# VectorE's order in the seven-product chunks: the products are read out first, the weight sums of the next chunk come second

### What is the reference?

```python
def swiglu(h, w_gate_up, w_down):
    g, u = jnp.split(h @ w_gate_up, 2, axis=-1)
    return (jax.nn.silu(g) * u) @ w_down
```

### Which lines change?

The call of `weight_sums` for the next chunk moves from the top of the chunk's loop to behind the wait for `prods_read`, so behind the readout of the chunk's own products and ahead of the scaling and of the product of gate and up. Nothing else differs; the instructions are the same in kind and number.

```diff
--- before.py
+++ after.py
@@ -1976,8 +1976,6 @@
 
                     def out(f, i):
                         return gu[:, par, :, f * S + i * P:f * S + (i + 1) * P]
-                    if c + 1 < N_CH:
-                        weight_sums(c + 1, nth)
                     dve.wait_ge(gate_full, t.count.get("up_full", 0) + 1)
                     then(dve.tensor_copy(u2, prod(bA, 0)))
                     tt(out(0, 0), u2, prod(bD, 0), ALU.add)
@@ -1990,6 +1988,8 @@
                     tt(out(1, 0), u4, prod(bC, 1), ALU.add)
                     tt(out(0, 1), u3, prod(bC, 0), ALU.add).then_inc(prods_read, 1)
                     dve.wait_ge(prods_read, t.up("prods_read"))
+                    if c + 1 < N_CH:
+                        weight_sums(c + 1, nth)
                     if alpha is None:
                         if c == 0:
                             scale_cols(4)
```

### Where does the old version spend its time?

The page is one execution under the profiler, slowest core; times in us unless marked ns, Lnnn a source line. Parts: engine busy times, 40 slices in busy tenths (PEclk is TensorE's granted clock), DMA queues, the critical chain, the costliest instruction groups (busy, mean ns, idle before and its releaser), DMA issues.

```text
span 2940.0 us, 80210 instructions
## 1 busy us (share of the span) xinstructions
PE 2798.7 (95%) x37718; PEld 2267.9 (77%) x37718; DVE 958.4 (33%) x1644; ACT 347.1 (12%) x717; POOL 18.5 (1%) x28
## 2 busy tenths in 40 slices
PE   8899998999899999999989999889999999999997
PEld 5677775677777676777657766579999998999997
DVE  1444444454644316444364343430000000000001
ACT  1210022100100103001330002410000000000000
POOL 1000000000000000000000000000000000000000
PEclk9999999999999999999999999999999999999999
DMA  7234313544434333354243443289999999999995
GB/s 220 101 129 164 137 58 121 214 142 163 151 131 171 132 142 129 130 173 144 99 152 112 168 144 113 101 304 358 352 367 358 359 367 351 366 353 353 365 365 182
DMA packets 438725, 620.43 MB, mean 211 GB/s; under 512 B 10678, under 2 KB 358076, under 8 KB 438364
## 3 DMA queue, kind: packets, MB, share of 16 engines
q1 hardware_dynamic: 435504, 606.14, 60.5%
q0 software_dynamic: 2400, 10.09, 1.1%
q10 hardware_dynamic: 588, 0.63, 0.1%
HBM read 615.77 MB, written 1.05 MB: 210 GB/s over the span
## 4 chain that ended last, share of the span: by engine, by line
PE 80%; DVE 10%; DMA 6%; issue 2%; ACT 2%; SPq 1%; DVEq 0%; ACTq 0%
PE ps L1755 20%; PE ps L1023 12%; PE ps L1182 12%; PE ps L1771 10%; PE ps L1110 9%; PE ps L1034 8%; DMA ring<-in_ffn_w_down 6%; PE ps L1672 2%; PE ps L1732 1%; PE ps L1705 1%; DVE arena L1906 1%; DVE arena L1904 1%; DVE ring L1905 1%; DVE arena L1907 1%; DVE arena L2059 1%
## 5 line engine op out<-in xcount | busy, mean ns | idle before, releaser
L1755 PE MATMUL ps<-arena,ring 128*64 128x96 f32 x10752 | 465.6, 246 | 9.2 <-issue 8.3
L1755 PEld LDWEIGHTS ps<-arena,ring 128*64 128x64 f32 x10752 | 453.3, 137 | 17.5 <-issue 16.3
L1110 PE MATMUL ps<-ring,arena 128*128 128x512 f32 x880 | 390.3, 597 | 0.0
L1023 PE MATMUL ps<-xT,ring 128*128 128x256 f32 (+2 forms) x1664 | 364.9, 380 | 2.5 <-DMA ring<-in_fox_w_in 1.5
L1023 PEld LDWEIGHTS ps<-xT,ring 128*128 128x128 f32 (+2 forms) x1664 | 313.1, 188 | 56.2 <-issue 8.4
L2585 DVE TENSOR_TENSOR arena<-arena,ps 128x192 f32<-128x192 f32 x112 | 39.6, 354 | 882.4 <-ACT arena L894 882.4
L1110 PEld LDWEIGHTS ps<-ring,arena 128*128 128x128 f32 x880 | 163.2, 190 | 193.2 <-issue 193.1
L1771 PE MATMUL ps<-arena,ring 128*64 128x96 f32 x5376 | 242.8, 246 | 10.9 <-issue 10.9
L1771 PEld LDWEIGHTS ps<-arena,ring 128*64 128x64 f32 x5376 | 232.1, 137 | 12.3 <-issue 12.3
L1182 PEld LDWEIGHTS ps<-xT,ring 128*64 128x64 f32 x2816 | 158.6, 140 | 54.7 <-issue 54.7
L1182 PE MATMUL ps<-xT,ring 128*64 128x128 f32 x2816 | 168.4, 279 | 24.5 <-DVE arena L1991 18.5
(11 more groups left out here) (443 smaller groups left out, 2297.5 us busy)
## 6 DMA issues: line engine op xcount, KB each, us to landing
ring<-in_ffn_w_gate_up SPq DMA_DIRECT2D x88, 1024.0 KB, 7.3
ring<-in_moe_w_gate SPq DMA_DIRECT2D x84, 1024.0 KB, 10.1
ring<-in_moe_w_up SPq DMA_DIRECT2D x84, 1024.0 KB, 12.6
ring<-in_moe_w_down SPq DMA_DIRECT2D x84, 1024.0 KB, 8.0
ring<-in_ffn_w_down SPq DMA_DIRECT2D x55, 1024.0 KB, 11.0
arena<-in_moe_w_gate SPq DMA_DIRECT2D x28, 1024.0 KB, 10.2
arena<-in_moe_w_up SPq DMA_DIRECT2D x28, 1024.0 KB, 12.5
arena<-in_moe_w_down SPq DMA_DIRECT2D x28, 1024.0 KB, 8.2
```

The costliest lines, as they stand in the source:

```text
L1023: ins = pe.matmul(o, lhsT=w[:, k, c0:c0 + m], rhs=rhs[:, k, :], start=(k == 0), stop=(k == kt - 1))
L1110: return pe.matmul(ps[:, 4 + 2 * i + h, :], lhsT=h_par[:, s * S + i * P:s * S + (i + 1) * P], rhs=w[:, s, h * 512:(h + 1) * 512], start=(c ...
L1755: ins = pe.matmul(ps[h, par, c0:c0 + CAP], lhsT=w[:, k, s * P + h.start:s * P + h.stop], rhs=xe[:, k, :], start=(k == 0), stop=(k == KD - 1))
```

### How long did it take before?

| what | value |
|---|---|
| time, median of 3 runs | 2942.74 us (2942.22 to 2945.31) |
| time of the profiled execution | 2941.75 us |
| its span | 2940.0 us |
| TensorE matmul busy | 2798.7 us (95%) |
| VectorE busy | 958.4 us (33%) |
| ScalarE busy | 347.1 us (12%) |
| granted TensorE clock, mean | 0.99 |
| chain that ended last, TensorE | 80% |
| chain that ended last, VectorE | 10% |
| chain that ended last, DMA | 6% |

### Did it help?

Change in run time: -0.33%.

| | before | after |
|---|---|---|
| time, median of 22 runs each | 2942.9 us (2937.95 to 2950.82) | 2932.79 us (2928.84 to 2952.4) |
| profiled execution, time | 2941.75 us | 2930.9 us |
| profiled execution, span | 2940.0 us | 2929.1 us |
| chain that ended last: TensorE, VectorE, DMA | 80%, 10%, 6% | 91%, 6%, 0% |

The ratio of the times is 0.9967, with a 95% interval of 0.9959 to 0.9975: 9.7 us less by the ratio, between 7.4 and 12.1 us.

The account below looks back on a forecast made before the run. TensorE was taken to bound the seven-product chunks, except for short stops awaiting VectorE's readout. Gain of 17.3 us less 6 us in chunk 1 makes 11.3 us, so 2931.5 us, range 2926 to 2938.

Parts of the forecast that it names:

- The gain from the stops: TensorE's waits for VectorE's readout ahead of chunks' products: all vanish except about 1.2 us ahead of chunk 1, gaining about 17.3 us.
- The price in chunk 1: Third product of chunk 1 waits for later weight sums: 1.4 us stall, perhaps 1.5, in four blocks, costing 6 us.
- The product of gate and up: In chunk 1's price: comes 5 us later but is needed only after a further set of products, costing nothing.
- The strongest way to a loss: Late transfers stall half of 36 later chunks by 1 us: about 2949 us; chance of over 0.2% slower 0.03.

### Why was the prediction right, and what it had slightly off?

The forecast was 2931.5 us, 11.3 us less than before; measured were 2932.79 us, 10.1 us less by the medians and 9.7 by the ratio. The mechanism, stops that go and a smaller stall that comes in chunk 1, is the one that the runs show. Two sizes in the blocks were somewhat off, and that the sum came so near is in part luck, as the end of this section says.

**The main cause.** VectorE works through its program in order. Before the change the readout of a chunk's products, in which VectorE puts them together out of PSUM, stood behind the sums of the next chunk's weights, and those behind the arrival of the weights, about 12.1 us after the chunk's start. 12.1 us, 5.0 us of sums and 3.1 us of readout make 20.2 us, but TensorE comes back for the four banks of PSUM that hold the products after 19.44 us. Ahead of chunks 2 to 10 it stopped for this 19 times, 15.2 us in all. Four more stops, 3.3 us, stood ahead of chunk 1, where no down projection separates the products. With the readout first the 19 are gone, and the four have 1.9 us. With the wait for the weights put back ahead of the readout, but not the sums, the kernel kept the time of the change (2932.36 us), so the wait for late weights alone stopped nothing; it took the wait and the work of the sums together in front of the readout. The Trainium skill, TensorE: Matmul & The Clock Gate, section "Architectural detail: the array is 16× 32×32, not 1× 128×128", says that VectorE's queue is strictly first in, first out. The trace agrees: in one chunk VectorE idled 16.16 us in front of the sums, until 12.1 us after the chunk's start, and read nothing out, though in the kernel after the readout begins 9.0 us after a chunk's start (591.05 - 582.05).

**The gain from the stops, forecast 17.3 us: right in kind, with two small errors of size.** The stops for the readout fell by 18.5 - 1.9 = 16.6 us. The forecast let 1.2 us stay, taking 0.31 us for each of the four stops ahead of chunk 1. That was read from one block and held for three; in the fourth block this stop was 2.40 us before and 0.94 us after. There VectorE came to the sums for chunk 1 only at 1545.12 in the kernel before, behind two other operations of 2.29 us each, so the sums ran until 1550.12 and the readout could start only then. The other error goes the other way. A stop costs more than its length: by the starts of the products the 19 stops of 15.2 us made their chunks 16.7 us longer, about 0.08 us more for each. By these starts 16.7 + 1.5 = 18.2 us were gained.

**The price in chunk 1, forecast 6 us: right.** Nothing lies between the products of chunk 0 and those of chunk 1, so sums that start behind the readout of chunk 0 come too late for the third product of chunk 1, which needs them. The forecast was 1.4 to 1.5 us in each of four blocks. TensorE waits 1.24 us by the records, and the chunk takes 20.89 instead of 19.44 us, 1.45 us more with the restart: 5.8 us in all. With chunk 0 alone left in the old order the kernel took 2925.18 us, 7.3 us less than the change; with the new order in chunk 0 alone it took 7.6 us more than before. So between a quarter and two fifths of what the new order gives in chunks 1 to 9 is lost in chunk 0: 4.3 of 17.0 us in the four blocks of one profiled execution each, 7.3 of 17.9 us by the medians.

**The product of gate and up, forecast 5 us later at no cost: no cost came, but later holds only for chunk 0.** In chunk 0 of the first block it ended 17.5 us after the chunk's start before and 22.3 us after. In the later chunks it comes sooner, since all of VectorE's work used to stand behind the late weights: it ended 22.4 us after the start of a chunk that ran into a stop and 21.4 us after the start of one that did not, and with the change 20.4 us. TensorE shows no wait for it in the down projection of either kernel.

**The strongest way to a loss, transfers so late that the sums stop TensorE in the later chunks: did not come.** The sums are never waited for beyond chunk 1 and end 4.7 us before they are needed. In the old order a stop of TensorE also let the next transfers catch up, as these are issued when the down projection ends, and a stop delays only the products behind it. The kernel before, the chunk whose products begin at 598.65, right after the stop of 0.80 us:

```profile
...
597.89 0.99 SPq L479 DMA_DIRECT2D ring<-in_ffn_w_gate_up  x2
...
609.79 1.23 DVE L1904 TENSOR_TENSOR arena<-ring 128x1024 f32<-128x1024 f32 x1 [9.10 <-DMA ring<-in_ffn_w_down]
...
617.40 0.41 DVE L1991 TENSOR_TENSOR arena<-arena,ps 128x256 f32<-128x256 f32 x1
...
618.09 3.71 PE L1182 MATMUL ps<-xT,ring 128*64 128x128 f32 x64
...
618.19 0.99 SPq L479 DMA_DIRECT2D ring<-in_ffn_w_gate_up  x2
...
```

Behind the stop the issue at 597.89 comes 0.76 us ahead of the products; without one, the issue at 618.19 comes 0.10 us behind them. The sums start 11.9 us after the first of these issues, much as elsewhere. So here they could start 11.1 us after the chunk's start, not 12, the readout ended at 617.81 and TensorE went on at 618.09 unhindered. That is why the chunks of 20.3 and 19.44 us mostly took turns and only 19 of the 36 later ones were stopped. A forecast that multiplied one stop of 0.80 us by all chunks would have been too large; the total of the waits had it right.

**What the two traces leave over.** From the first product of chunk 0 to that of chunk 10 the four blocks took 776.5 us before and 763.8 us after, 12.7 us less. The terms make 18.2 - 5.8 = 12.4 us. The rest is TensorE's clock after a stop: the kernel before lost 1.7 us by it in chunk 1 of the fourth block, the kernel after 1.4 us at the start of the second. Outside these stretches the profiled execution after took 1.8 us more. That is no cost of the change as far as can be seen: its first changed block began 2.3 us later, behind a part in which the kernels are the same, and over the six profiled executions of this case that start lies anywhere from 543.92 to 549.68 us. So the blocks gained 1.4 us more than forecast, and the other stretches of these two executions took 1.8 us back, which is luck; this part was read from one execution of each kernel.

### What carries over to other kernels?

On an engine that works in order, put what another engine will wait for ahead of what can wait, and above all ahead of work whose own input comes late. Then look at the ends of the loop by themselves: the same order that is free in the steady state, where a 7 us stage lies between, took back 5.8 us in the first step, where that stage is missing. Count stops from the total of the waits, not from one stop times the number of steps, since a stop can spare the next step its own.

### What did the runs show of the hardware beside this?

TensorE's granted clock after a stop did not follow from the stop's length alone. Granted clock by stretch in the kernel before; the columns are the window, its length, the busy times of PE, PEld, DVE, ACT and POOL, PEclk, DMA share and GB/s:

```profile
...
785.40:788.00 2.60, 0.01 (x1) 0.03 (x1) 2.53 (x5) 2.43 (x4) 0.06 (x1) 1.00 1.06 371
788.00:792.00 4.00, 3.99 (x74) 4.00 (x76) 3.83 (x8) 0.00 (x0) 0.00 (x0) 1.00 1.06 359
1550.90:1553.30 2.40, 0.01 (x2) 0.04 (x2) 2.23 (x8) 0.01 (x1) 0.00 (x0) 1.00 0.00 0
1553.30:1556.50 3.20, 3.20 (x38) 3.20 (x40) 2.52 (x3) 0.62 (x1) 0.00 (x0) 0.64 0.00 0
...
```

And in the kernel after:

```profile
...
786.30:788.80 2.50, 0.00 (x0) 0.00 (x0) 2.43 (x5) 2.39 (x4) 0.01 (x1) 0.90 1.08 376
788.80:792.00 3.20, 3.14 (x32) 3.17 (x34) 2.57 (x6) 0.00 (x0) 0.00 (x0) 0.54 1.08 363
1546.10:1547.00 0.90, 0.01 (x1) 0.00 (x0) 0.82 (x3) 0.00 (x0) 0.00 (x0) 1.00 0.00 0
1547.00:1550.00 3.00, 2.96 (x54) 2.99 (x56) 2.93 (x3) 0.00 (x0) 0.00 (x0) 1.00 0.00 0
...
```

Ahead of the second block TensorE stood 2.60 us in both kernels. Before, it went on at a full clock (1.00, 2.4 GHz); after, at 0.54, near the lower level of 1.2 GHz, in the next 3.2 us, and the first 64 matmuls took 5.10 instead of 3.71 us. In the six profiled executions of this case these 64 matmuls, always behind the same stop of 2.60 us, took 3.71 us twice and 5.10, 5.14, 5.17 and 6.60 us. In the fourth block the stop of 2.40 us ahead of chunk 1 was followed by a lower clock before (0.64 in the next 3.2 us); after the change the stop was 0.94 us and the clock stayed full. The first 64 matmuls of that chunk, before:

```profile
...
1553.29 5.38 PE L1182 MATMUL ps<-xT,ring 128*64 128x128 f32 x64 [2.40 <-DVE arena L1991]
...
```

and after:

```profile
...
1547.05 3.71 PE L1182 MATMUL ps<-xT,ring 128*64 128x128 f32 x64 [0.94 <-DVE arena L1989]
...
```

So one stop cost 1.7 us beyond its length in one kernel, and a like one 1.4 us in the other, in different places. The Trainium skill, TensorE: Matmul & The Clock Gate, Part 1: The HAM clock gate, calls the lower clock the idle state that activity releases, and says that the point of change varies between runs; the six times behind one and the same stop agree. Differences of one or two microseconds between two single profiles can come from this alone.
